# LN1 in the channel mixer's column blocks, on VectorE alone, with the first eight up tiles taken block by block

### What does this kernel compute?

```python
def layer_norm(x, g, b, eps=LN_EPS):
    xf = x.astype(jnp.float32)
    mu = jnp.mean(xf, -1, keepdims=True)
    var = jnp.mean(jnp.square(xf - mu), -1, keepdims=True)
    return ((xf - mu) * lax.rsqrt(var + eps) * g + b).astype(x.dtype)

def conv_ffn(x, conv_prev, lp):
    T = x.shape[1]
    up = x @ lp['w_up']                                    # 2048 -> 2 x 5632
    ext = jnp.concatenate([conv_prev, up], axis=1)
    c = lp['conv_b']
    for i in range(CONV_W):                                # CONV_W = 3
        c = c + ext[:, i:i + T] * lp['conv_w'][i]
    gate, val = c[..., :D_FF], c[..., D_FF:]
    y = (jax.nn.gelu(gate, approximate=False) * val) @ lp['w_down']
    return y, ext[:, -(CONV_W - 1):]

def run(x, pos, layer_states):                             # DEPTH = 1
    h = layer_norm(x, ln_in_g, ln_in_b)
    ...
    m, kb, vb, wkv, sh = token_mixer(h, pos, csh, cw, ck, cv, lp)   # ends in ... @ w_out
    h = layer_norm(ALPHA * h + m, ln1_g[l], ln1_b[l])
    f, cb = conv_ffn(h, cf, lp)
    h = layer_norm(ALPHA * h + f, ln2_g[l], ln2_b[l])
```

### What was edited?

LN1 is cut at the channel mixer's columns: `LB` has blocks of 352, 352, 320 and the 34 others. The last sum over f is made in halves. All pieces are centred and scaled on VectorE, GpSimd's loop goes; ScalarE's gain and bias follow piece by piece. The two halo columns are made within block 0, the sample columns and block 2 between the first pairs of the channel mixer. Eight weight tiles instead of six are taken at the head, all of them for block 0, then for block 1, then for block 2, and a product waits only for the blocks that it reads. The first loads of four of the eight weight slots wait for the first half of the last residual instead of the whole.

```diff
 YCH = [(0, 352), (352, 352), (704, 354)]
...
-HEAD = 6
+HEAD = 8
...
 def up_order(g):
     if g == 0:
-        head = [(ft, 0) for ft in range(HEAD)] + [(ft, ci) for ft in range(HEAD) for ci in (1, 2)]
+        head = [(ft, ci) for ci in range(3) for ft in range(HEAD)]
...
 def pair_order(g):
     if g == 0:
-        head = [(j, (0,)) for j in range(HEAD // 2)] + [(j, (1, 2)) for j in range(HEAD // 2)]
+        head = [(j, (ci,)) for ci in range(3) for j in range(HEAD // 2)]
...
     BL = [(0, 512), (512, 512), (1024, TX)]
+    LB = [(0, 352), (352, 352), (704, 320), (1024, TX)]
+    LORDER = (0, 3, 1, 2)
+    def sums_of(b):
+        return {0: (0,), 1: (0, 1), 2: (1,), 3: (2,)}[b]
...
-        for bi in (0, 2, 1):
...
+        for b in LORDER:
+            c0, n = LB[b]
+            pm, free1 = ring.take(("m1", b))
+            p2, free2 = ring.take(("m2", b))
+            for w in s.need("pe", *[("zs1", i) for i in sums_of(b)], *[("zs2", i) for i in sums_of(b)], *free1, *free2): pe.wait_ge(*w)
+            mm(pm[:, 0:n], onesM[:], zs1[:, c0:c0 + n], True, True).then_inc(*s.inc("pe_done", ("m1", b)))
+            mm(p2[:, 0:n], onesM[:], zs2[:, c0:c0 + n], True, True).then_inc(*s.inc("pe_done", ("m2", b)))
...
                 wt = wsl[SLOT[("up", ft)]]
                 c0, n = YCH[ci]
...
-                for w in s.need("pe", ("ld", "up", ft), ("h1x",), ("h1", 15, 0), *([("h1", 15, 1)] if ci else []), *free): pe.wait_ge(*w)
+                for w in s.need("pe", ("ld", "up", ft), *([("h1x",), ("h1", 15, 0)], [("h1", 15, 0), ("h1", 15, 1)], [("h1", 15, 1), ("h1", 15, 2), ("h1s",)])[ci], *free): pe.wait_ge(*w)
...
-            for w in s.need("act", ("zr", f), *([("zs2", f - 2, "main")] if f >= 2 else [])): act.wait_ge(*w)
-            act.activation(zsq[f % 2][:, 0:1024], Zt[f][:, :], AF.Square).then_inc(*s.inc("act_done", ("zq", f)))
+            for half in (0, 1) if f == 15 else (None,):
+                c0, n = (0, 1024) if half is None else BL[half]
+                for w in s.need("act", ("zr", f) if half is None else ("zr", f, half), *([("zs2", f - 2, "main")] if f >= 2 else [])): act.wait_ge(*w)
+                act.activation(zsq[f % 2][:, c0:c0 + n], Zt[f][:, c0:c0 + n], AF.Square).then_inc(*s.inc("act_done", ("zq", f) if half is None else ("zq", f, half)))
...
-        for bi in (0, 2, 1):
...
+        def mean1(b):
+            c0, n = LB[b]
+            for w in s.need("act", ("m1", b), ("zs2", 14, "main"), ("zs2", 0), ("zs2", 1)): act.wait_ge(*w)
+            act.activation(zsq[0][:, c0:c0 + n], ring.at(("m1", b))[:, 0:n], AF.Square).then_inc(*s.inc("act_done", ("zm2", b)))
+            act.copy(zmu[:, c0:c0 + n], ring.at(("m1", b))[:, 0:n]).then_inc(*s.inc("act_done", ("zmu", b), ("rd", ("m1", b))))
+        def inverse1(b):
+            c0, n = LB[b]
+            for w in s.need("act", ("zvar", b)): act.wait_ge(*w)
+            act.activation(zrs[:, c0:c0 + n], zrs[:, c0:c0 + n], AF.Ln, bias=LN_EPS, scale=1.0).then_inc(*s.inc("act_done", ("zln", b)))
+            for w in s.need("act", ("zln", b)): act.wait_ge(*w)
+            act.activation(zrs[:, c0:c0 + n], zrs[:, c0:c0 + n], AF.Exp, scale=-0.5).then_inc(*s.inc("act_done", ("zrs", b)))
+        def affine1(f, b):
+            c0, n = LB[b]
+            for w in s.need("act", ("zn1", f, b)): act.wait_ge(*w)
+            act.activation(h1T[:, f, 2 + c0:2 + c0 + n], Zt[f][:, c0:c0 + n], AF.Identity, bias=vec[:, V_L1B + f:V_L1B + f + 1],
+                           scale=vec[:, V_L1G + f:V_L1G + f + 1]).then_inc(*s.inc("act_done", ("h1", f, b)))
+        mean1(0)
+        inverse1(0)
+        for b in LORDER[1:]:
+            mean1(b)
+        for f in range(16):
+            affine1(f, 0)
+            if f in (1, 4, 7):
+                inverse1({1: 3, 4: 1, 7: 2}[f])
+        for f in range(16):
+            affine1(f, 1)
         def affine(ft, ci):
...
-        for g in range(2):
...
+        def gated(j, cis):
+            for ci in cis:
+                affine(2 * j, ci)
+            for ci in cis:
+                c0, n = YCH[ci]
+                affine(2 * j + 1, ci)
+                for w in s.need("act", ("cv0", 2 * j, ci)): act.wait_ge(*w)
+                act.activation(accs[ci][:, 0:n], accs[ci][:, 0:n], AF.Gelu).then_inc(*s.inc("act_done", ("gelu", j, ci)))
+        for i, (j, cis) in enumerate(pair_order(0)):
+            if i in (2, 3):
+                for f in range(8 * (i - 2), 8 * (i - 1)):
+                    affine1(f, 2)
+            gated(j, cis)
+        for j, cis in pair_order(1):
+            gated(j, cis)
...
                 dst = Zx[:, f, :] if bi == 2 else Zt[f][:, c0:c0 + n]
...
                 r_ = dve.scalar_tensor_tensor(dst, h_, ALPHA, ring.at(("op", f, bi))[:, 0:n], ALU.mult, ALU.add)
-                r_.then_inc(*s.inc("dve_done", ("rd", ("op", f, bi)), *([("zx", f)] if bi == 2 else [("zr", f)])))
+                r_.then_inc(*s.inc("dve_done", ("rd", ("op", f, bi)), *([("zx", f)] if bi == 2 else [("zr", f), ("zr", f, bi)])))
+                if f == 15 and bi < 2:
+                    for w in s.need("dve", ("zr", f, bi), ("zs1", f - 1, "main")): dve.wait_ge(*w)
+                    dve.tensor_tensor(zs1[:, c0:c0 + n], zs1[:, c0:c0 + n], Zt[f][:, c0:c0 + n], ALU.add).then_inc(*s.inc("dve_done", ("zs1", bi)))
+            if f == 15:
+                break
...
-        s.stamp("dve_done", ("zs1", 0))
-        s.stamp("dve_done", ("zs1", 1))
...
-        def variance(bi):
...
-        def centred(f, bi):
...
+        def variance(b):
+            c0, n = LB[b]
+            for w in s.need("dve", ("m2", b), ("zm2", b)): dve.wait_ge(*w)
+            dve.tensor_tensor(zrs[:, c0:c0 + n], ring.at(("m2", b))[:, 0:n], zsq[0][:, c0:c0 + n], ALU.subtract).then_inc(*s.inc("dve_done", ("zvar", b), ("rd", ("m2", b))))
+        def centred(f, b):
+            c0, n = LB[b]
             z = Zt[f][:, c0:c0 + n]
...
-        def scaled(f, bi):
-            c0, n = BL[bi]
+            for w in s.need("dve", ("zmu", b), ("zq", 15, 0), ("zq", 15, 1)): dve.wait_ge(*w)
+            dve.tensor_tensor(z, z, zmu[:, c0:c0 + n], ALU.subtract).then_inc(*s.inc("dve_done", ("zc1", f, b)))
+        def scaled(f, b):
+            c0, n = LB[b]
             z = Zt[f][:, c0:c0 + n]
...
-        mine = [f for f in range(16) if f % 4 != 3]
+            for w in s.need("dve", ("zc1", f, b), ("zrs", b)): dve.wait_ge(*w)
+            dve.tensor_tensor(z, z, zrs[:, c0:c0 + n], ALU.mult).then_inc(*s.inc("dve_done", ("zn1", f, b)))
+        def pieces(b, f0, f1):
+            for f in range(f0, f1 + 1):
+                if f < f1:
+                    centred(f, b)
+                if f > f0:
+                    scaled(f - 1, b)
+        def few(nm, t0, t1):
+            n, z = t1 - t0, Zx[:, :, t0:t1]
+            mu_, rs_ = (x[:, 1024 + t0:1024 + t1].unsqueeze(1).to_broadcast([128, 16, n]) for x in (zmu, zrs))
+            for w in s.need("dve", ("zmu", 3), ("zrs", 3), ("zqx",)): dve.wait_ge(*w)
+            dve.tensor_tensor(z, z, mu_, ALU.subtract).then_inc(*s.inc("dve_done", ("zx1", nm)))
+            for w in s.need("dve", ("zx1", nm)): dve.wait_ge(*w)
+            dve.tensor_tensor(z, z, rs_, ALU.mult).then_inc(*s.inc("dve_done", ("zx2", nm)))
+            for w in s.need("dve", ("zx2", nm)): dve.wait_ge(*w)
+            dve.tensor_tensor(z, z, b3(vec[:, V_L1G:V_L1G + 16], n), ALU.mult).then_inc(*s.inc("dve_done", ("zx3", nm)))
+            for w in s.need("dve", ("zx3", nm)): dve.wait_ge(*w)
+            dve.tensor_tensor(z, z, b3(vec[:, V_L1B:V_L1B + 16], n), ALU.add).then_inc(*s.inc("dve_done", ("zx4", nm)))
+            for w in s.need("dve", ("zx4", nm)): dve.wait_ge(*w)
         variance(0)
-        for i in range(len(mine) + 1):
...
+        for f in range(17):
+            if f < 16:
+                centred(f, 0)
+            if f:
+                scaled(f - 1, 0)
+            if f == 1:
+                variance(3)
+            if f == 4:
+                variance(1)
+            if f == 6:
+                few("first", TS, TX)
+                dve.tensor_scalar(h1T[:, :, 0:2], Zx[:, :, TS:TX], flag[:, 0:1], None, ALU.mult).then_inc(*s.inc("dve_done", ("h1x",)))
+            if f == 7:
                 variance(2)
-            if i == 5:
...
+        pieces(1, 0, 16)
...
         for g in range(2):
-            for j, cis in pair_order(g):
+            for i, (j, cis) in enumerate(pair_order(g)):
+                if g == 0 and i == 2:
+                    few("sample", 0, TS)
+                    dve.memset(h1T[:, :, 1026:1028], 0.0)
+                    dve.tensor_copy(h1T[:, :, 1028:1028 + TS], Zx[:, :, 0:TS]).then_inc(*s.inc("dve_done", ("h1s",)))
+                if g == 0 and i in (2, 3):
+                    pieces(2, 8 * (i - 2), 8 * (i - 1))
                 for ft in (2 * j, 2 * j + 1):
                     for ci in cis:
                         convolved(ft, ci)
...
         def load_ffn(i):
             x, slot, last = LOADS[i]
```

(46 more changed lines are left out.)

### What does the profiler show before the change?

How to read it: one execution, slowest core, us unless ns; L and a number is a source line. 1 busy time by engine, 2 the same in 40 slices (tenths; PEclk the granted TensorE clock), 3 DMA queues, 4 the chain that set the end, 5 groups by cost and what they waited for, 6 DMA issues and landing times.

```text
span 2602.6 us, 60096 instructions; the slowest of 8 cores (2586.1 to 2602.6 us)
## 1 busy us (share of the span) xinstructions
PE 2167.4 (83%) x23352; PEld 1277.8 (49%) x23352; DVE 1373.9 (53%) x2904; ACT 1079.9 (41%) x2108; POOL 625.4 (24%) x711
## 2 busy tenths in 40 slices
PE   1777777778887888877877993999999999999994
PEld 0334444445444444434433442666666666666662
DVE  2556566545565556534445337666641156666457
ACT  2676566545655556522344114333320033333124
POOL 0334243323332333312333237000001100001100
PEclk9989888778898899858886897999999999999997
DMA  5332344333332333262000224544434544443745
GB/s 123 83 74 50 75 91 78 63 83 67 82 59 44 56 50 51 43 124 46 1 1 3 49 49 69 83 74 74 71 59 70 91 82 74 74 74 54 115 78 145
DMA packets 62134, 177.90 MB, mean 68 GB/s; under 512 B 11968, under 2 KB 20832, under 8 KB 58880
## 3 DMA queue, kind: packets, MB, share of 16 engines
q0 software_dynamic: 41088, 139.15, 32.6%
q1 hardware_dynamic: 20768, 34.93, 4.1%
HBM read 300.40 MB, written 12.79 MB: 120 GB/s over the span
## 4 chain that ended last, share of the span: by engine, by line
PE 67%; ACT 11%; DVE 11%; issue 7%; POOL 2%; DMA 1%; DVEq 0%; ACTq 0%; SPq 0%; POOLq 0%
PE pIPa L712 12%; PE pIPb L712 11%; PE pVB L712 10%; PE pPS L712 8%; PE pVA L712 6%; PE pVC L712 6%; PE pR L712 5%; PE pVB L713 3%; PE pVA L713 3%; PE pR L713 2%; ACT P L1345 2%; DVE WT L1658 2%; PE pVC L713 1%; ACT WT L1246 1%; DMA S_s<-swkv_in 1%
## 5 line engine op out<-in xcount | busy, mean ns | idle before, releaser
L712 PE MATMUL pIPa<-hT,wsl 128*128 128x512 bf16 (+1 forms) x800 | 209.7, 402 | 3.2 <-DVE carry_p L1544 2.0
L712 PE MATMUL pIPb<-hT,wsl 128*128 128x512 bf16 (+1 forms) x768 | 198.5, 395 | 2.2 <-DVE carry_p L1544 2.2
L712 PE MATMUL pVB<-h1T,wsl 128*128 128x354 bf16 (+1 forms) x1056 | 166.5, 315 | 33.3 <-ACT h1T L1405 33.3
L2014 POOL DMA_DIRECT2D wsl<-w_up x88 | 46.6, 532 | 505.0 <-PE pVB L712 121.8
L1658 DVE TENSOR_TENSOR WT<-pVB,WT 128x512 bf16<-128x512 f32 (+1 forms) x131 | 89.3, 681 | 148.2 <-PE pVB L713 136.7
L712 PEld LDWEIGHTS pVB<-h1T,wsl 128*128 128x128 bf16 x1056 | 102.9, 97 | 92.2 <-issue 34.1
L713 PE MATMUL pVA<-Lk,WT 64*64 64x64 bf16 (+1 forms) x2624 | 75.0, 199 | 78.8 <-ACT WT L1246 77.8
L2000 POOL DMA_DIRECT2D wsl<-w_rw x98 | 58.2, 594 | 312.0 <-PE pIPa L712 131.8
L713 PEld LDWEIGHTS pVA<-Lk,WT 64*64 64x64 bf16 (+1 forms) x2624 | 58.3, 112 | 135.5 <-issue 134.9
L712 PEld LDWEIGHTS pIPa<-hT,wsl 128*128 128x128 bf16 x800 | 70.7, 105 | 100.2 <-issue 51.3
L2081 POOL TENSOR_TENSOR S_p<-St,PC 128x256 f32<-128x256 f32 x64 | 53.0, 828 | 275.3 <-DVE St L1689 267.0
(11 more groups left out here) (583 smaller groups left out, 5258.0 us busy)
## 6 DMA issues: line engine op xcount, KB each, us to landing
wsl<-w_rw POOLq DMA_DIRECT2D x98, 512.0 KB, 5.3
wsl<-w_up POOLq DMA_DIRECT2D x88, 512.0 KB, 5.2
wsl<-w_dn POOLq DMA_DIRECT2D x64, 352.0 KB, 5.6
xt<-xseq SPq DMA_DIRECT2D x16, 1024.0 KB, 5.6
wsl<-w_out POOLq DMA_DIRECT2D x16, 512.0 KB, 5.2
wab<-w_att POOLq DMA_DIRECT2D x5, 1024.0 KB, 25.3
h1T<-w_dn POOLq DMA_DIRECT2D x12, 352.0 KB, 18.0
y_main<-RB SPq DMA_DIRECT2D x8, 352.0 KB, 2.3
```

The lines of the kernel that those rows point to most:

```text
L712: return pe.matmul(out, lhsT, rhs, start=start, stop=stop)
L2014: pool.dma_start(out=wsl[slot][:], in_=w_up[x[1]]).then_inc(*s.inc("w_slot%d" % slot, ("ld",) + x, by=16))
```

### What were the times without the change?

| what | value |
|---|---|
| time, median of 3 (lowest to highest) | 2603.2 us (2600.24 to 2610.34) |
| the profiled execution: its own time, its span | 2604.89 us, 2602.6 us |
| spans of the eight cores | 2586.1 to 2602.6 us |
| TensorE matmul, weight load, VectorE, ScalarE, GpSimd: busy | 2167.4, 1277.8, 1373.9, 1079.9, 625.4 us |
| chain that ended last, by engine | PE 67%, ACT 11%, DVE 11%, issue 7%, POOL 2% |
| up products, line 712, `pVB<-h1T,wsl`: idle before, releaser | 33.3 us, ACT `h1T` line 1405 |
| the same, `pVA<-h1T,wsl` | 1.8 us, ACT `h1T` line 1405 |
| TensorE busy in 1571 to 1594, 1594 to 1607, 1626 to 1650 us | 1.08, 1.58, 24.00 us; granted clock 0.62, 0.50, 1.00 |

### What was expected?

Everything behind the stage was taken as TensorE-bound. Starting 21.3 us sooner, less bank waits of 3.3 and 6.6 us, plus the old 1.8 us, gives net 13 us; a restart costs up to 2.6 us, leaving about 11: 2592 us, range 2584 to 2600.

### Did it help?

New time over old: 0.9951, so close to no change.

| | before | after |
|---|---|---|
| time, median of six runs each | 2606.12 us | 2593.81 us |
| ratio, 95% interval | | 0.9951 (0.9934 to 0.9969) |
| profiled execution: time, span | 2604.89, 2602.6 us | 2591.04, 2589.4 us |
| mean span of its eight cores | 2594.7 us | 2583.2 us |
| the same over 9 and 4 runs | 2595.7 us | 2584.2 us |

A die at a lower clock showed in some runs of either kernel (medians include them; ratios, and mean spans over several runs, do not). The changed kernel is 0.49% faster, 12.8 us by the ratio and 11.5 us by the mean spans; on which side of 0.5% the gain lies the interval does not settle. The forecast of 2592 us was 1.8 us low.

The account below looks back on a forecast made before the run.

Parts of the forecast that it names:

- The stage has nothing beside it and all behind it is bound by TensorE: Between output projection and channel mixer only LN1 runs; from 1624.25 TensorE has no gap, so the gain should reach the end.
- Pieces of 352 columns spaced 0.43 us: In LN1 on VectorE without GpSimd's tensor work: 352-column pieces follow each other every 0.43 us; 32 take 13.8 us.
- Mean and variance 4.5 us sooner: First block of LN1: both begin about 4.5 us sooner, near 1566, since half of the last sum is early.
- Two changes shorten the wait: TensorE's 33.33 us wait for h1T: VectorE's subtraction runs without GpSimd's tensor work, and the first mean and variance begin sooner.
- first up product 21.3 us sooner: Start of the channel mixer: LN1's first block ends near 1583 and TensorE starts near 1584.1, 21.3 us sooner.
- Waits of 3.3 and 6.6 us for banks at products 12 and 14: Channel mixer's head: TensorE's banks hold eight products, so these two wait 3.3 and 6.6 us.
- VectorE's two lumps of work: After pairs 0 and 1: sample columns and half of block 2 hold VectorE 10.9 us, the other half 7.4 us.
- One slow restart of the clock costs up to 2.6 us more: TensorE behind a bank wait: two products take 7.42 us instead of 4.8, as after the 33 us wait before.
- the old 1.8: TensorE's wait for the second half of h1T at 1624.25 in the kernel before, 1.81 us, forecast to go.
- Net about 11 us, 2592 us: Whole kernel: net 13 us from start and waits, less up to 2.6 us for a slow restart, leaves about 11 us.
- The way to slower: GpSimd's eight weight issues or loads slow VectorE: 32 pieces at 1.15 us, 37 us, about 2612 us; chance of slower 0.04.

### Why the prediction held, and where it was off

Distances are counted from the start of TensorE's last eight matmuls of the output projection, means of the eight cores where no core is named. Up products are numbered from 0; product 24 is the first of the ninth weight tile.

The main cause of the measured gain: GpSimd's tensor work is gone from LN1. Beside it a VectorE piece of 512 columns takes 1.67 us from start to start, without it 0.60 us. With that alone done to the kernel before (all pieces on VectorE, everything else as it was) the first up product came 9.0 us sooner and product 24 8.8 us sooner; the kernel took 2597.97 us against 2605.86, ratio 0.9970. The whole change takes 11.3 us off the same distance. So the blocks, the earlier sums, the larger head and the order of ScalarE's work add only 2.5 us to it: they start TensorE another 12.4 us sooner and lose 9.9 us of that in the head. The share depends on the kernel around it: with a quarter of the pieces of its first two blocks given back to GpSimd the changed kernel lost 8.2 us at the first product but only 4.2 us at product 24.

The 9.0 us went through ScalarE. In the kernel before it takes the inverse of the second block's variance ahead of all 16 gain-and-bias steps of the first block, and VectorE makes that variance behind eleven pieces of the first block and the short one. The eleven pieces, with a variance of 34 columns among them, took 16.2 us beside GpSimd's and 7.1 us without them. ScalarE's 16 steps then ran at a stretch from 32.1 to 43.5 us, and without GpSimd from 23.1 to 34.4 us, and TensorE began 0.1 us later. VectorE's own last piece of the block ended at 37.4 and 33.2 us. So ScalarE's order has a part in the 9.0 us. An estimate from these rows: the kernel before with ScalarE following piece by piece, GpSimd left in place, would start near 38.5 us (37.4 and the 1.1 us that the changed kernel has from last piece to product), 5 us sooner. No run tried that: how much of the gain the order alone would bring is not shown.

The Trainium skill, page "SBUF — State Buffer", section "SBUF: two separate sides", says that VectorE and GpSimd share one pair of ports, that a VectorE operation with two SBUF inputs and a GpSimd operation that reads SBUF exclude each other, and that the loser is blocked for the whole instruction. The traces agree: the engines alternate (1.67 us at 512 columns, 1.17 at 352), and an operation with one input in PSUM is not held up (0.51 us).

Point by point:

- *The stage has nothing beside it and all behind it is bound by TensorE, so what is won reaches the end.* Right. From product 24 to the end each core takes 935.1 to 935.8 us before and after.
- *Pieces of 352 columns spaced 0.43 us.* Right: 0.43 to 0.44 us.
- *Mean and variance 4.5 us sooner.* Near: 3.9 us behind the projection instead of 8.3, 4.4 us sooner. Of this 3.6 us are the half sums: with the last sum whole again variance and first product came 3.6 us later.
- *Two changes shorten the wait (VectorE without GpSimd, the earlier mean); first up product 21.3 us sooner.* Right in size: 43.6 us behind the projection before, 22.2 after, 21.4 us. The list of causes is short by one that stood on the same path: ScalarE's 16 steps behind the second block's inverse. The narrower pieces and the two halo columns in place of 34 are in the forecast's sum, but not told apart from the rest.
- *Waits of 3.3 and 6.6 us for banks at products 12 and 14.* Right in place and cause, 3.2 and 6.1 us measured. VectorE's two lumps of work took 10.1 and 6.5 us where 10.9 and 7.4 were forecast, and with the 1.5 us that it then waited for ScalarE, which the forecast does not name, 11.6 and 8.0 us: that the bank waits came within 0.5 us is in part luck. Without VectorE's pieces of block 2 (the 320 columns postponed into the head) both waits went and product 24 came 12.0 us sooner than in the changed kernel.
- *One slow restart of the clock costs up to 2.6 us more.* Near: products 14 and 15, behind the 6.1 us wait, took 6.86 us instead of the 4.8 of an ordinary two, 2.05 us more; product 12, behind 3.2 us, took an ordinary 2.4. The forecast's 2.6 us set 7.42 us, which runs to the end of the last matmul, against 4.8 us from start to start; like for like the restart before cost 2.45 us. The small term left out is the first restart, which was taken as equal to the one before: products 0 and 1 took 7.74 us against 7.25, 0.5 us more. Sum of what the head returns on core 2: 7.5 (9.3 of waits less the old 1.8) + 2.05 + 0.5 = 10.0 us, of 10.2 measured there.
- *Net about 11 us, 2592 us.* The stage gave 11.3 us, the mean spans over several runs 11.5 us. The ratio gives 12.8 us with an interval of 8 to 17, since the end of the projection scatters by as much as 17 us from core to core. The forecast started from 2603.2 us, the median of before was now 2606.12 us: that the time itself came within 1.8 us is partly luck.
- *The way to slower: weight issues or loads slow VectorE as GpSimd's tensor work did.* It did not happen. The eight weight issues run from 1562.65 to 1566.92 on core 2, and the VectorE pieces inside that stretch take 0.51 to 0.53 us like those behind it; the loads fill the DMA engines from 1567 to 1582 (share 1.03), and the pieces there stand at 0.52 us too. The issues themselves take 4.27 us, as before, where VectorE stood still beside them. The same page of the Trainium skill, section "Who interferes with whom", says that a probe saw `tensor_copy` stall DMA and `tensor_tensor` not; the trace agrees for `tensor_tensor`.

What no run separates: how much of the 8.8 us of earlier start that neither GpSimd's absence nor the half sums explain (21.4 − 9.0 − 3.6) is the narrower block, the two halo columns in place of 34, or ScalarE no longer held by the second block's inverse. VectorE's timelines on core 2 of the kernel before with all pieces on VectorE and of the changed one give an estimate for most of the 12.4 us between these two: 4.4 us from the earlier variance, 5.2 us from 31 spacings of 0.43 instead of 0.60 us, 2.5 us from the halo columns (1.3 us instead of 3.8). They reach TensorE only because ScalarE now follows piece by piece. The sizes need not add either: with GpSimd put back the changed kernel started 8.2 us later, with GpSimd taken from the old one 9.0 us sooner. Another place for block 2's pieces was not tried.

### What carries over to other kernels?

Before splitting elementwise work between VectorE and GpSimd, compare the spacing of VectorE's operations beside it and without it: here the pieces on GpSimd made those that VectorE did beside them take 2.8 times as long. Then look at what waits for them: here a third engine's program order turned 4.2 us at the last piece into 9.0 us at the consumer. A stage that is started sooner by postponing part of its work meets that work again: count how far the consumer can run ahead (here eight banks, about 19 us of products) and set the postponed work against it, since 16.6 us of it ahead of the third and fourth pair (1604.10 to 1614.16 and 1618.69 to 1625.20 in the timeline of VectorE) returned nearly half of the 21.4 us won. Measure such a change from a mark just ahead of the stage to a mark just behind it; that distance agreed within 0.4 us over eight cores before and after, where the end of the stage ahead of it scattered over 17 us.

### What did the runs show of the hardware?

- Beside GpSimd's pieces even a small VectorE operation with two SBUF inputs waits its turn: 32 elements of each partition took 0.91 us instead of 0.18, while an operation of 352 columns with one input in PSUM took its ordinary 0.51 us.
- The turns are not fair. In the kernel before, GpSimd's piece at the start of the second block met a VectorE that already ran back to back, and was held until VectorE had finished its work of 19 us; 1.27 us is what a later piece of the same size took alone. GpSimd's timeline of the slowest core before:

```profile
1594.13 20.61 POOL L2162 TENSOR_TENSOR Zt<-Zt,zsq 128x512 f32<-128x512 f32 x1 [8.34 <-ACT zsq L1400]
...
1616.11 1.27 POOL L2162 TENSOR_TENSOR Zt<-Zt,zsq 128x512 f32<-128x512 f32 x1
```

- TensorE's first products behind a wait do not cost the same each time. Behind the 13.4 us wait, the first took 4.67 us from start to start on core 2 of the changed kernel, and 3.79 us on core 2 of the same kernel without VectorE's pieces of its third block; the granted clock of 1567 to 1582 us was 0.61, of 1582 to 1590 us 0.63, and of 1590 to 1614 us 1.00 on core 2 of the changed kernel. What makes the difference between the two is not shown. Here the stretches as the profile of core 2 after has it (busy time and count of each engine, then granted clock, DMA share, GB/s):

```profile
1567.00:1582.00 15.00, 1.59 (x6) 0.77 (x5) 14.58 (x38) 12.59 (x25) 0.00 (x0) 0.61 1.03 170
1582.00:1590.00 8.00, 8.00 (x34) 4.35 (x35) 8.00 (x20) 6.14 (x9) 0.00 (x0) 0.63 0.86 173
1590.00:1614.00 24.00, 23.88 (x160) 15.17 (x157) 19.89 (x45) 13.24 (x21) 0.00 (x0) 1.00 0.00 1
1614.00:1628.00 14.00, 4.96 (x32) 3.03 (x32) 10.53 (x25) 8.81 (x15) 0.00 (x0) 0.91 0.00 0
1628.00:1636.00 8.00, 7.86 (x39) 4.56 (x40) 6.43 (x12) 3.74 (x7) 0.00 (x0) 0.73 0.00 1
```
